# Conditioning pieces that hold shift and scale of the same row blocks, with the first two projections begun between them

**Profiler page.** One profiled execution on the slowest core, in us unless ns is written; L12 is line 12 of the kernel. 1 busy time (PEld: TensorE's weight loads), 2 busy tenths in 40 slices (PEclk: granted clock), 3 DMA queues, 4 the chain that ended last, 5 costly groups with the idle time before them and its releaser, 6 DMA issues.

```text
span 979.3 us, 9732 instructions
## 1 busy us (share of the span) xinstructions
PE 814.9 (83%) x2932; PEld 453.5 (46%) x2932; DVE 647.4 (66%) x1666; ACT 411.6 (42%) x1150; POOL 279.6 (29%) x260
## 2 busy tenths in 40 slices
PE   4899989999889979788688789687777777778775
PEld 4544678888874534444354355232322222222221
DVE  5422439976269786976767866867858577586644
ACT  3101122242247777733242635544544344443433
POOL 0000000000034533553243435354343432534420
PEclk8699979988888889999999999999899999999999
DMA  9983406774068999999999999999999999999993
GB/s 366 428 336 103 156 0 229 295 313 196 22 257 349 368 421 406 377 422 418 420 418 419 420 417 422 421 421 422 421 422 421 421 422 421 421 422 422 419 423 127
DMA packets 47475, 342.84 MB, mean 350 GB/s; under 512 B 5376, under 2 KB 6592, under 8 KB 10688
## 3 DMA queue, kind: packets, MB, share of 16 engines
q0 software_dynamic: 36864, 268.45, 66.5%
q1 hardware_dynamic: 10112, 73.31, 18.9%
q10 hardware_dynamic: 448, 0.46, 0.2%
HBM read 341.16 MB, written 1.05 MB: 349 GB/s over the span
## 4 chain that ended last, share of the span: by engine, by line
DMA 43%; PE 32%; DVE 12%; ACT 5%; issue 4%; POOL 4%; DVEq 0%; SPq 0%; ACTq 0%; POOLq 0%
DMA extra<-in_uv,arena 26%; DMA arena<-in_uv,arena 11%; PE banks L730 7%; PE banks L480 7%; PE banks L514 5%; DMA ring<-in_uv,arena 4%; DVE extra L1557 2%; PE banks L683 2%; PE banks L672 2%; POOL extra L833 2%; POOL arena L833 1%; DVE arena L1557 1%; PE banks L606 1%; PE banks L557 1%; PE banks L702 1%
## 5 line engine op out<-in xcount | busy, mean ns | idle before, releaser
L730 PE MATMUL banks<-extra 128*128 128x512 f32 x500 | 253.2, 640 | 61.4 <-ACT extra L1059 61.2
L833 POOL DMA_INDIRECT extra<-in_uv,arena x136 | 151.4, 1113 | 471.3 <-DVE arena L1540 314.9
L1049 ACT ACTIVATE arena<-arena 128x1 f32<-128x1 f32 x256 | 51.7, 202 | 327.6 <-DVE arena L1557 327.0
L730 PEld LDWEIGHTS banks<-extra 128*128 128x128 f32 x500 | 91.5, 198 | 201.8 <-ACT extra L1059 118.4
L730 PE MATMUL banks<-arena,extra 128*128 128x512 f32 x296 | 143.9, 615 | 33.0 <-ACT extra L1059 33.0
L1557 DVE CUSTOM_DVE_ANT_0 extra<-extra 128x1024 f32<-128x1024 f32 x80 | 97.9, 1226 | 51.2 <-DMA extra<-in_uv,arena 50.4
L833 POOL DMA_INDIRECT arena<-in_uv,arena x80 | 85.3, 1066 | 125.1 <-PE banks L730 51.7
L730 PEld LDWEIGHTS banks<-arena,extra 128*128 128x128 f32 x296 | 51.5, 190 | 116.2 <-ACT extra L1059 73.3
L1059 ACT ACTIVATE extra<-tab,arena 128x128 f32<-128x128 f32 x235 | 94.3, 401 | 7.7
L1557 DVE CUSTOM_DVE_ANT_0 extra<-extra,arena 128x1024 f32<-128x1024 f32 x56 | 68.6, 1226 | 42.8 <-DMA extra<-in_uv,arena 42.2
L730 PE MATMUL banks<-ring,extra 128*128 128x512 f32 x144 | 73.9, 640 | 26.4 <-ACT extra L1059 26.2
(11 more groups left out here) (249 smaller groups left out, 1083.0 us busy)
## 6 DMA issues: line engine op xcount, KB each, us to landing
arena<-in_w_late SPq DMA_DIRECT2D x24, 512.0 KB, 8.1
arena<-in_w_ada SPq DMA_DIRECT2D x5, 2048.0 KB, 8.9
arena<-in_w_ada SPq DMA_DIRECT2D x6, 1024.0 KB, 13.6
arena<-in_w_in SPq DMA_DIRECT2D x3, 2048.0 KB, 30.0
extra<-in_w_gate SPq DMA_DIRECT2D x3, 2048.0 KB, 8.8
extra<-in_w_ada SPq DMA_DIRECT2D x3, 2048.0 KB, 8.7
extra<-in_w_br SPq DMA_DIRECT2D x2, 2048.0 KB, 15.1
arena<-in_w_wq SPq DMA_DIRECT2D x2, 2048.0 KB, 17.8
```

Of the source, the lines that this page charges most:

```text
L730: last = nc.tensor.matmul(acc[tt][:, half * 512:(half + 1) * 512], diag[i % DIAGS], uv_slot[SLOT[v]][:, D + half * 512:D + (half + 1) * 51 ...
L833: nc.gpsimd.indirect_dma_start(uv_slot[SLOT[g]], None, A["uv"], bass.IndirectOffsetOnAxis(ap=expert[:, g:g + 1], axis=0)).then_inc(uv_in[S ...
L1049: link(nc.scalar.activation(gel[:, v:v + 1], dots[:, v:v + 1], ACT.Gelu))
```

**Starting point.**

| | before |
|---|---|
| median of 3 runs | 974.99 us (972.5 to 977.83) |
| profiled execution | 981.11 us, span 979.3 us |
| busy in the span | PE 814.9, DVE 647.4, ACT 411.6, POOL 279.6 us |
| mean granted TensorE clock | 0.944 of full |
| PEclk by fortieths of the span (24.5 us each) | 8699979988888889999999999899999999999999 |
| DMA share, same slices | 9983406774068999999999999999999999999993 |
| chain that ended last | DMA 43%, PE 32%, DVE 12%, ACT 5%, POOL 4%, issue 4% |

**Task.**

```python
mod = silu(c) @ ada_w + ada_b                     # ada_w: 1024 x 6144
sh1, sc1, g1, sh2, sc2, g2 = split(mod, 6)        # 1024 values each
h = rms_norm(x, norm1_g) * (1 + sc1) + sh1        # 256 x 1024
z = h @ w_in                                      # split into q_n, kc, vc, ..., qi, ki, wi, g_m
# two attention branches (nsa, dsa) on z, merged by sigmoid gates of g_m
x = x + g1 * (merge(o_nsa, o_dsa) @ w_out)
h = rms_norm(x, norm2_g) * (1 + sc2) + sh2
x = x + g2 * peer_ffn(h)                          # top-16 of 16384 experts, 8 heads: 128 row pairs gathered per token
out = rms_norm(x, final_g)
```

**Patch.** The columns of `ada_w` that make up the first four pieces are put in another order on the host: piece `m` now holds the shift and the scale of row blocks `2m` and `2m+1`. The loads become pieces 0 and 1, chunks 0 and 1 of `w_in`, pieces 2 and 3, chunks 2 to 4; the two compression weights are issued behind chunk 3. Each piece's two partial sums are now added on VectorE for all four pieces, so that TensorE has four multiplications for a piece in place of eight. `mod`, `scale1` and the two blocks of `hT` are made for each piece by itself. The multiplications of chunks 0 and 1 are the same ones, cut into parts of two row blocks that are done in another order and accumulate in four banks.

```diff
-LOADS = [("ada", m) for m in range(4)] + [("win", m) for m in range(len(CHUNKS))]
+LOADS = [("ada", 0), ("ada", 1), ("win", 0), ("win", 1), ("ada", 2), ("ada", 3)] + [("win", m) for m in range(2, len(CHUNKS))]
...
-                if n == CHUNK_NO["win", 1]:
+                if n == CHUNK_NO["win", 3]:
...
                 if m < 4:
                     for c in range(4):
-                        for i in range(1 if m == 3 else 2):
-                            last = nc.tensor.matmul(B[7][:, 4 * m + c:4 * m + c + 1], ada_part[m % 2][i][:, c * P:(c + 1) * P],
-                                                    ones[:, 0:1], start=(i == 0), stop=(i == 1 or m == 3))
+                        last = nc.tensor.matmul(B[6 + m % 2][:, 4 * m + c:4 * m + c + 1], ada_part[m % 2][0][:, c * P:(c + 1) * P],
+                                                ones[:, 0:1], start=True, stop=True)
...
-            for m in range(4):
-                ada(m)
+            ada(0)
+            ada(1)
+            def project_part(c, tt, k0):
+                w = chunk(pe, "win", c)[:, 0:KT * CHUNK_COLS[c]].rearrange("p (k n) -> p k n", k=KT)
+                for k in (k0, k0 + 1):
+                    pe.wait_ge(h_ready, k + 1)
+                    last = nc.tensor.matmul(B[2 * c + tt][:, 0:CHUNK_COLS[c]], hT[:, k, tt * P:(tt + 1) * P],
+                                            w[:, k, :], start=(k == 0), stop=(k == KT - 1))
+                if k0 == KT - 2:
+                    last.then_inc(z_done, 1)
...
-            project(0, 0)
-            project(1, 1)
+            for k0 in (0, 2):
+                for tt in range(TT):
+                    project_part(0, tt, k0)
+            project_part(1, 0, 0)
+            project_part(1, 0, 2)
+            project_part(1, 1, 0)
+            ada(2)
+            project_part(1, 1, 2)
+            project_part(0, 0, 4)
+            ada(3)
+            project_part(0, 1, 4)
+            for tt in range(TT):
+                project_part(1, tt, 4)
+            for c in range(2):
+                for tt in range(TT):
+                    project_part(c, tt, 6)
...
-            for m in range(1, 4):
-                ada_start(m)
-            for k in range(KT):
-                act.wait_ge(x_scaled, k + 1)
-                nc.scalar.activation(hT[:, k, :], hT[:, k, :], ACT.Identity, bias=mod[:, k:k + 1]).then_inc(h_ready, 1)
+            def shift1(m):
+                for k in (2 * m, 2 * m + 1):
+                    act.wait_ge(x_scaled, k + 1)
+                    nc.scalar.activation(hT[:, k, :], hT[:, k, :], ACT.Identity, bias=mod[:, k:k + 1]).then_inc(h_ready, 1)
+            ada_start(1)
+            shift1(0)
+            shift1(1)
+            ada_start(2)
+            ada_start(3)
+            shift1(2)
+            shift1(3)
...
+                parts = ada_part[m % 2]
+                V.tensor_tensor(parts[0], parts[0], parts[1], ALU.add).then_inc(ada_summed, 1)
+            def modulate(m):
+                two = [t.rearrange("p (s k) -> p s k", s=2)[:, :, 2 * m:2 * m + 2] for t in (mod[:, 0:2 * KT], param("ada_b")[:, 0:2 * KT])]
+                dve.wait_ge(ada_done, m + 1)
+                link(V.tensor_tensor(two[0], B[6 + m % 2][:, 4 * m:4 * m + 4].rearrange("p (s k) -> p s k", s=2), two[1], ALU.add))
+                s1 = scale1[:, 2 * m:2 * m + 2]
+                link(V.scalar_tensor_tensor(s1, mod[:, KT + 2 * m:KT + 2 * m + 2], 1.0, param("g1")[:, 2 * m:2 * m + 2], ALU.add, ALU.mult))
+                for k in (2 * m, 2 * m + 1):
+                    V.scalar_tensor_tensor(hT[:, k, :], x3[:, k, :], scale1[:, k:k + 1], rstd[:, :], ALU.mult, ALU.mult).then_inc(x_scaled, 1)
...
-            for m in range(4):
-                if m == 1:
-                    dve.wait_ge(root_ready, 1)
-                    link(V.reciprocal(rstd[:, :], rstd[:, :]))
-                ada_rest(m)
-            dve.wait_ge(ada_done, 4)
-            link(V.tensor_tensor(mod[:, 0:2 * KT], B[7][:, 0:2 * KT], param("ada_b")[:, 0:2 * KT], ALU.add))
-            link(V.tensor_scalar(scale1[:, :], mod[:, KT:2 * KT], 1.0, None, ALU.add))
-            link(V.tensor_tensor(scale1[:, :], scale1[:, :], param("g1"), ALU.mult))
-            for k in range(KT):
-                V.scalar_tensor_tensor(hT[:, k, :], x3[:, k, :], scale1[:, k:k + 1], rstd[:, :], ALU.mult, ALU.mult).then_inc(x_scaled, 1)
+            ada_rest(0)
+            dve.wait_ge(root_ready, 1)
+            link(V.reciprocal(rstd[:, :], rstd[:, :]))
+            ada_rest(1)
+            modulate(0)
+            modulate(1)
+            ada_rest(2)
+            ada_rest(3)
+            modulate(2)
+            modulate(3)
...
+    cols = np.arange(6 * D)
+    cols[0:2 * D] = cols[0:2 * D].reshape(2, 4, 2 * P).transpose(1, 0, 2).reshape(-1)
...
-        "w_ada": blocks(a["ada_w"][0]),
+        "w_ada": blocks(a["ada_w"][0][:, first_pieces()]),
```

More of the change, by code:

```diff
@@ L477, in project @@
                     for k in range(KT):
-                        if c == 0 and tt == 0:
-                            pe.wait_ge(h_ready, k + 1)
                         last = nc.tensor.matmul(B[n % 4][:, 0:CHUNK_COLS[c]], hT[:, k, tt * P:(tt + 1) * P],
@@ L1170, in ada_rest @@
                     ins = V.scalar_tensor_tensor(part, w[:, k, :], silu[:, k:k + 1], part, ALU.mult, ALU.add)
[L1171 to L1178, removed]
@@ L1192, in _ @@
-            for k in range(KT):
-                V.scalar_tensor_tensor(hT[:, k, :], x3[:, k, :], scale1[:, k:k + 1], rstd[:, :], ALU.mult, ALU.mult).then_inc(x_scaled, 1)
+                    ins.then_inc(dve_step, 1)
+                    steps[0] += 1
+                    summed[m, k] = steps[0]
+                dve.wait_ge(dve_step, steps[0])
+                parts = ada_part[m % 2]
[8 more added lines that the diff above has]
+                    V.scalar_tensor_tensor(hT[:, k, :], x3[:, k, :], scale1[:, k:k + 1], rstd[:, :], ALU.mult, ALU.mult).then_inc(x_scaled, 1)
@@ L1671, in constants, with first_pieces @@
     return tab
+def first_pieces():
+    cols = np.arange(6 * D)
+    cols[0:2 * D] = cols[0:2 * D].reshape(2, 4, 2 * P).transpose(1, 0, 2).reshape(-1)
+    return cols
 def late_pieces(ada_w, w_br, w_out, peer_wq):
```

**Estimate beforehand.** TensorE was taken to bound the stretch of projections from 35.1 to 64.45 us. Starting near 25, they would end near 57, gaining 7.5 us and giving 967.5 us, range 963.0 to 972.5.

**After the run.** The edit saved 0.66% of the run time.

| | before | changed |
|---|---|---|
| median of 20 runs | 975.68 us (969.89 to 982.95) | 972.09 us (961.43 to 978.43) |
| ratio, 95% interval | | 0.9934 (0.9905 to 0.9964) |
| profiled execution | 981.11 us, span 979.3 us | 961.43 us, span 959.6 us |
| mean granted TensorE clock of it | 0.944 | 0.966 |
| TensorE begins chunk 0 | 35.12 us | 24.91 us |

By the ratio the kernel is faster by 0.66%, by the medians by 0.37%: the medians lie 3.6 us apart, the ratio stands for 6.4 us, and the two profiled spans differ by 19.7 us. The ratio is taken over the fast runs alone, which leaves out the changed kernel's two longest (977.45 and 978.43 us), while the medians and ranges are of all twenty runs, whose means lie 5.9 us apart. The first things to look at are therefore marks inside the trace, which do not carry the noise of the whole.

The account below looks back on a forecast made before the run.

Parts of the forecast that it names:

- Start near 25 us: First projection on TensorE: VectorE done with piece 1 at about 23.3 us, then reduction, scale and shift until about 25.
- Weights landing at 23, 28, 33 and 38 us: Loads at 413 GB/s, 5.1 us per 2 MB: chunk 0 lands at 23, chunk 1 28, piece 2 33, piece 3 38.
- Slow beginning of 2.6 us: First projections on TensorE: 2.6 us more than the 13.2 us of sixteen multiplications, for a beginning at half clock.
- a wait of 1 us for row block 4: TensorE done near 41 us, block 4 ready at 42.5 after VectorE's 2.8 us behind piece 3: one microsecond of waiting.
- reductions of 2 us: Reductions on TensorE before the other half of the projections of chunks 0 and 1: about 2 us.
- forecast end: End of the projections of chunks 0 and 1: near 57 us rather than at 64.45, 7.5 us gained.
- The rest shifts as a whole: Everything behind the projections of chunks 0 and 1: moves earlier as a whole with their end, 7.5 us gained.
- Kept at half clock for the whole stretch: Short reductions and waits hold TensorE at 0.50: projections 53 us, end near 81, kernel about 991; chance of slower 0.06.

**Why the forecast of 967.5 us came out at 972.1, and what the gain is made of.**

The main cause of the gain: TensorE multiplies chunks 0 and 1 of the input projection while the second half of the conditioning weights is still being loaded and summed. It begins at 24.91 us instead of 35.12, and hands over at 56.51 instead of 64.45.

- **Start near 25 us.** Right: 24.91. Pieces 0 and 1 arrive as before, and VectorE's two further sums of 0.7 us were rightly counted.
- **Weights landing at 23, 28, 33 and 38 us, worked out from one landing and 413 GB/s.** Right, each forecast up to a microsecond too late: chunks 0 and 1 landed at 22.6 and 27.1, and VectorE goes on with the second half of piece 2 at 32.15 and of piece 3 at 37.11, both released by the load. That the order of the loads is what counts was shown with the old order put back alone: chunk 0 then landed at 32.8, TensorE stood idle from 24.89 to 32.89 us, and its stretch ended at 63.75.
- **Slow beginning of 2.6 us, a wait of 1 us for row block 4, reductions of 2 us.** Each a little off, in both directions. The first 14 multiplications took 14.78 us where 8 of 0.85 and 6 of 0.8 make 11.6, so the beginning cost 3.2; the wait did not occur in the changed kernel; the reductions took 1.6. The forecast end was 57, the measured one 56.51, and part of that closeness is that these errors cancel. The wait was a real one all the same, hidden behind the slower beginning: in the two experiments that kept this front unaltered and changed only what follows it, the clock in 26 to 33 us was 0.77 and 0.80 rather than 0.66, TensorE was done sooner and waited 1.0 and 1.2 us for row block 4, which needs VectorE to be through with piece 3. These stretches ended at 56.79 and 56.89 us, no earlier than 56.51. So the last loads and VectorE bound the front nearly as tightly as TensorE does, and a faster beginning alone gained nothing here. The slow beginning is the granted clock: 0.50 in 20 to 26 us, 0.66 in 26 to 33, 1.00 from 33, so of the two levels 1.2 and 2.4 GHz it had the lower one until TensorE had been working without a gap for some time. The Trainium skill (TensorE: Matmul & The Clock Gate, Part 1, "What's actually happening") states that a throttled state is the default and that activity releases it. In this stretch the trace agrees, with 0.50 before and 1.00 behind; at the very start it does not, as its row for 0 to 8 us has 1.00 with no multiplication in it.
- **"The rest shifts as a whole".** Held. With 24.0 us of idle multiplications put in behind the stretch the kernel took 25.8 us more by the medians and 21.7 by the ratios; with 20.6 us of multiplications left out behind it, 21.5 less by the medians and 22.3 by the ratios. With the early projections alone undone the stretch ended 15.3 us later and the kernel took 17.2 us more. The marks inside the profiles are sharper than these totals. With the early projections undone and with the 24 us put in, the way from the end of the stretch to the first gather of the expert stage took 211.3 and 211.2 us, as in the kernel before (211.3). From that gather to the end seven of eight profiles took 702.1 to 703.6 us, wherever it began between 247.6 and 292.1 (the eighth, a long execution with the old load order, 706.3). The expert stage keeps DMA full (share 1.02 in 400 to 600 us and 1.01 in 600 to 900), yet takes nothing back, because its first gather is itself released by VectorE's work before it and moves with it.
- **"Kept at half clock for the whole stretch", the way to 991 us.** Did not happen: the two reductions between the parts take 0.79 us each, and the clock stays at 1.00 across them.
- **The total was off by 4.6 us, and no step of the front accounts for it.** 967.5 was the median of three runs, 974.99, less 7.5. Over 20 runs the medians were 975.68 and 972.09, and the result lies at the upper edge of the forecast range of 963.0 to 972.5. Of the 4.6 us, 0.7 is the level of the kernel before and 3.9 is that the medians differ by 3.6 rather than 7.5. The means of the same runs differ by 5.9, and over everything that was measured the changed kernel's mean is 970.7 us (30 runs) and the other's 977.1 (62 runs), 6.4 us apart, with a standard error near 1.1. The 7.9 us of the mark inside the trace are 1.4 standard errors away, so the totals agree with it but could not have shown it. What was left out of the forecast is how much one kernel moves by itself: the changed kernel's 20 runs span 961.4 to 978.4 us, and they follow the mean granted clock, 961.43 us at 0.966 and 974.63 at 0.942. One slope common to both kernels, fitted to the 72 runs that have a clock on record, gives 7.0 us for 0.01 of clock.

The stretch after 120 us shows where this clock comes and goes. In the first profiles the first group of index logits, 16 records behind a wait of 2.4 us for ScalarE, took 3.63 us before and 2.05 changed, and the branch outputs (some 95 records, from 222.8 us before and 207.5 changed) 13.37 and 10.66. The diff touches neither, and with the changed front but half of three later chunks left out the first group took 3.78 us again. Of the 19.7 us between the two first profiles 7.9 is the earlier hand-over and 11.3 arose between it and the first gather (211.3 us before, 200.0 changed), mostly in such groups; behind the gather the two differ by 0.5. So the profiled pair overstates the gain: of the changed kernel's 30 runs only three reached a mean clock of 0.963 or more, and its two profiles are among them. The Trainium skill (TensorE: Matmul & The Clock Gate, Part 1, "What's actually happening") states that the number of slow multiplications varies between runs of one kernel. The traces agree for one group: a gate projection, 16 records from 129.8 us on, took 6.57 and 4.97 us in the two profiles of the kernel before. The group of index logits did not vary so, with 3.63 and 3.54 us in the two profiles of the kernel before and 2.05 in both of the changed one.

What stays open: whether the changed kernel's place in time makes the higher clock behind it likelier. Its mean over 30 runs is 0.9522 against 0.9505 in 42 of the kernel before. At equal clock the common slope puts the two kernels 5.4 us apart; but the mean clock contains the first 56 us, where the change itself raises it from 0.79 to 0.88, so that "equal" is not equal behind them. An estimate from these numbers speaks against the idea: if the mean is taken over time, that raise alone is worth 0.09 x 56 / 970 = 0.005, and the means differ by only 0.0017, so behind the first 56 us the changed kernel's clock was on average not higher than the other's. Its two profiles, both high, say the opposite. No run separates the two.

**What to carry to other kernels.**

Where the first large products wait for a chain of loads, look at what one half of the loads would allow: if pieces are cut so that each finishes some row blocks completely, and the operand of the product is loaded ahead of the remaining pieces, the product runs in the time of those loads. Both parts are needed here: without the load order TensorE waited 8.0 us, without the early parts the kernel was 17 us slower. Judge a gain under 1% by marks inside the trace, and check with one delay put in and one piece of work left out that such a shift reaches the end, again by marks: the stretch between two of them was the same to 0.1 us in three kernels, where the medians of twenty runs showed 3.6 us of a gain of 7.9. Do not take the gain from a pair of profiles either; this pair showed 19.7.

**What was not expected of the hardware.**

- Execution times of one unchanged kernel on one core spread over 17 us, and the mean granted clock, between 0.942 and 0.966, goes with most of it (correlation -0.89 in 20 runs of the changed kernel). A gap of the same length can be followed by either clock: TensorE waited 2.4 us for ScalarE before 117.3 us in the changed kernel and before 125.3 in the kernel before, and the same group behind it ran in 2.05 and 3.63 us. What decides between them stays open.
- Loads of 1 and 2 MB that were issued one after the other within a few microseconds ran at a total of 413 to 446 GB/s and landed in the order of issue: 23, 28, 33 and 38 us worked out from one known landing, 22.6 and 27.1 seen for chunks 0 and 1, 32.15 and 37.11 for the second halves of pieces 2 and 3.
